# A Mamba-2 scan on one core: channel-major products within a chunk, token-major state part

**Trace summary.** How to read it: one execution, slowest core, us unless ns; L and a number is a source line. 1 busy time by engine, 2 the same in 40 slices (tenths; PEclk the granted TensorE clock), 3 DMA queues, 4 the chain that set the end, 5 groups by cost and what they waited for, 6 DMA issues and landing times.

```text
span 2337.3 us, 35150 instructions
## 1 busy us (share of the span) xinstructions
PE 2242.7 (96%) x14625; PEld 2154.8 (92%) x14625; DVE 1287.3 (55%) x2021; ACT 702.0 (30%) x1220; POOL 849.9 (36%) x437
## 2 busy tenths in 40 slices
PE   7999999999999999999999999999999999999997
PEld 7989999999999999999889889989988998899987
DVE  4655455323232327444785783776487467774456
ACT  4522011000000004223446442335235224342235
POOL 0014344333334435332114543453444444343321
PEclk9999999999999999999999999999999999999999
DMA  7641111111111113343212421332242124143332
GB/s 236 206 132 45 50 44 50 37 47 52 45 45 45 45 45 118 120 136 127 65 39 82 136 71 48 91 108 71 61 124 75 47 74 123 40 132 115 130 127 91
DMA packets 256711, 202.98 MB, mean 87 GB/s; under 512 B 7483, under 2 KB 239627, under 8 KB 255541
## 3 DMA queue, kind: packets, MB, share of 16 engines
q1 hardware_dynamic: 206302, 128.81, 19.0%
q10 hardware_dynamic: 50279, 72.35, 9.4%
HBM read 180.68 MB, written 21.14 MB: 86 GB/s over the span
## 4 chain that ended last, share of the span: by engine, by line
PE 76%; DVE 12%; ACT 6%; DMA 3%; issue 3%; POOL 1%; ACTq 0%; DVEq 0%; SPq 0%; POOLq 0%
PE acc L803 43%; PE acc L832 11%; PE acc L1100 5%; PE acc L860 2%; PE acc L996 2%; PE acc L1247 2%; PE acc L1396 1%; DVE bc L2506 1%; DMA w_raw<-in_w_xa_k 1%; PE acc L1214 1%; PE acc L1046 1%; PE M L1228 1%; PE acc L1152 1%; PE acc L1389 1%; PE acc L1401 1%
## 5 line engine op out<-in xcount | busy, mean ns | idle before, releaser
L666 POOL TENSOR_TENSOR w_hi<-w_raw,zero 128x1024 fp32r<-128x1024 f32 x147 | 289.5, 1970 | 1150.6 <-PE acc L803 804.9
L803 PE MATMUL acc<-h_hi,w_hi 128*128 128x344 f32 x2472 | 553.4, 332 | 10.4 <-DVE q_lo L2351 4.3
L803 PE MATMUL acc<-h_lo,w_hi 128*128 128x344 f32 x2472 | 526.9, 322 | 0.0
L803 PE MATMUL acc<-h_hi,w_lo 128*128 128x344 f32 x2472 | 524.7, 321 | 0.0
L803 PEld LDWEIGHTS acc<-h_hi,w_hi 128*128 128x128 f32 x2472 | 414.3, 190 | 33.3 <-issue 24.6
L803 PEld LDWEIGHTS acc<-h_lo,w_hi 128*128 128x128 f32 x2472 | 419.9, 190 | 0.0
L803 PEld LDWEIGHTS acc<-h_hi,w_lo 128*128 128x128 f32 x2472 | 415.1, 189 | 0.0
L669 POOL TENSOR_TENSOR w_lo<-w_raw,w_hi 128x1024 fp32r<-128x1024 f32 x147 | 391.4, 2662 | 11.5
L2204 DVE TENSOR_TENSOR x<-acc,x 128x1032 f32<-128x1032 f32 x144 | 177.1, 1232 | 279.8 <-PE acc L832 217.4
L2506 DVE SCALAR_TENSOR_TENSOR xb<-raw,prm,xb 128x1024 f32<-128x1024 f32 x48 | 95.9, 1999 | 112.2 <-ACT xb L1875 111.0
L1902 ACT ACTIVATE dec<-dec,acs_p 128x128 f32<-128x128 f32 x256 | 78.1, 388 | 52.7 <-DMA dec<-acs_rows 52.7
(11 more groups left out here) (386 smaller groups left out, 3972.6 us busy)
## 6 DMA issues: line engine op xcount, KB each, us to landing
w_raw<-in_w_in_even SPq DMA_DIRECT2D x48, 512.0 KB, 3.8
w_raw<-in_w_in_odd SPq DMA_DIRECT2D x41, 512.0 KB, 3.9
cache<-in_cache_mem_k ACTq DMA_DIRECT2D x16, 1024.0 KB, 7.9
cache<-in_cache_mem_v ACTq DMA_DIRECT2D x16, 1024.0 KB, 5.2
dec<-acs_rows ACTq DMA_DIRECT2D x32, 512.0 KB, 4.8
w_raw<-in_w_xa_k SPq DMA_DIRECT2D x16, 512.0 KB, 5.4
w_raw<-in_w_xa_v SPq DMA_DIRECT2D x16, 512.0 KB, 4.1
w_raw<-in_w_out_even SPq DMA_DIRECT2D x16, 512.0 KB, 3.6
```

Of the source, the lines that this page charges most:

```text
L666: pool.tensor_tensor(hi, raw_ap, zcol.to_broadcast([P, width]), ALU.add).then_inc(w_hi_done, 1)
L803: ins = pe.matmul(acc[a][:, n * 512:n * 512 + CH], wt[:, s, w], mv[:, k, n * CH:(n + 1) * CH], start=(k == 0 and j == 0), stop=(k == KT - ...
```

**Timings so far.**

| what | value |
|---|---|
| time, median of 3 runs | 2335.88 us |
| profiled execution, its own time | 2339.14 us |
| span of its trace | 2337.3 us |
| PE busy | 2242.7 us (96%) |
| PEld busy | 2154.8 us (92%) |
| DVE busy | 1287.3 us (55%) |
| ACT busy | 702.0 us (30%) |
| POOL busy | 849.9 us (36%) |
| granted TensorE clock | 0.99 |

**Task.**

```python
def ssd_scan(x, dt, A, Bm, Cm, s0):
    ...
    a_cs = jnp.cumsum(dt * A, axis=2)
    xdt = x * dt[..., None]
    seg = a_cs[:, :, :, None] - a_cs[:, :, None, :]
    decay = jnp.exp(jnp.where(causal, seg, -jnp.inf))
    cb = jnp.einsum('bclgn,bcsgn->bclsg', Cm, Bm)
    y_diag = jnp.einsum('bclsge,bcsgep->bclgep', cb[..., None] * decay, xdt)
    to_end = jnp.exp(a_cs[:, :, -1:] - a_cs)
    chunk_states = jnp.einsum('bcsgn,bcsgep->bcgepn', Bm, xdt * to_end[..., None])
    chunk_decay = jnp.exp(a_cs[:, :, -1])
    ...                       # s = chunk_decay * s + chunk_states, one chunk after the other
    y_off = jnp.einsum('bclgn,bcgepn->bclgep', Cm, s_in) * jnp.exp(a_cs)[..., None]
    y = (y_diag + y_off).reshape((b, L) + x.shape[3:])
    return y, s_fin

# in mamba2_mixer
    y = y + d_skip.astype(f32).reshape(G, E)[..., None] * xs
    yg = y.reshape(b, L, G, E * P) * jax.nn.silu(z.astype(f32)).reshape(b, L, G, E * P)
```

**Change tried.** Products within a chunk: xdt becomes the stationary operand (128x64 for a head) and the masked decay the moving one (128x128), so that the result has channels on partitions; head e goes to partitions 0 to 63 for even e, 64 to 127 for odd e. VectorE adds this result and the skip term into xb straight from PSUM. The state part alone stays on token rows, is turned by TensorE, and is then added into xb by one more VectorE instruction. TensorE's diagonal products wait for the read of the previous chunk's (`ydiag_added`). On ScalarE, the decays of chunk c+2 are made in iteration c (before: c+1), their loads are issued one chunk further ahead, and the first gate tile is taken out before the first copy of B. On VectorE the state part's scaling is moved ahead of the next chunk's scalings of x.

```diff
@@ chunk_diag (TensorE)
                     pe.wait_ge(xdt_ready, m + 1)
+                    if c:
+                        pe.wait_ge(ydiag_added, m)
                     for e in range(E):
-                        ins = pe.matmul(acc[1][:, e * 64:(e + 1) * 64], dec[m % 3][:, e, :], xdt[:, c % 2, e * 64:(e + 1) * 64],
-                                        start=True, stop=True)
+                        half = slice(64 * (e % 2), 64 * (e % 2) + 64)
+                        ins = pe.matmul(acc[1][half, e // 2 * P:(e // 2 + 1) * P], xdt[:, c % 2, e * 64:(e + 1) * 64], dec[m % 3][:, e, :],
+                                        start=e < 2, stop=e >= E - 2)
                     ins.then_inc(ydiag_done, 1)
@@ end of a group (TensorE)
-                pe.wait_ge(ynat_ready, 8 * g + 8)
+                pe.wait_ge(ydiag_added, 8 * g + 8)
@@ ssm_group (ScalarE)
+                def chunk_parts(c):
+                    b_natural(c)
+
...
-                b_natural(0)
                 z_in(0, 1, ACT.Silu)
+                chunk_parts(0)
                 for c in range(TT):
-                    if 2 <= c < TT - 1:
-                        decays(g, c + 1)
                     if c < TT - 1:
-                        b_natural(c + 1)
+                        chunk_parts(c + 1)
                     if 1 <= c < TT - 2:
-                        act.wait_ge(ydiag_done, TT * g + c)
-                        decay_load(g, c + 2)
+                        decays(g, c + 2)
+                    if c < TT - 3:
+                        act.wait_ge(ydiag_done, TT * g + c + 1)
+                        decay_load(g, c + 3)
                     if c == 2:
                         z_in(1, 0, ACT.Copy)
@@ ssm_group (VectorE)
-                    if c < TT - 1:
-                        x_dt(c + 1)
-                        x_end(c + 1)
                     if c:
                         dve.wait_ge(y_turned, m)
                     else:
                         dve.wait_ge(s_stored, 16 * g + 1)
                     dve.wait_ge(yoff_done, m + 1)
-                    step(dve.tensor_tensor(v8(y_nat[:, :]), v8(acc[1][:, 1024:1536]), per_head(acs_e, c), ALU.mult))
+                    dve.tensor_tensor(v8(y_nat[:, :]), v8(acc[1][:, 1024:1536]), per_head(acs_e, c), ALU.mult).then_inc(ynat_ready, 1)
+                    if c < TT - 1:
+                        x_dt(c + 1)
+                        x_end(c + 1)
                     dve.tensor_tensor(v8(S[:, :]), v8(S[:, :]), per_head(cdec, c), ALU.mult).then_inc(s_decayed, 1)
                     if c < TT - 1:
                         decay_cb(c + 1)
                     dve.wait_ge(ydiag_done, m + 1)
-                    dve.tensor_tensor(y_nat[:, :], acc[1][:, 0:512], y_nat[:, :], ALU.add).then_inc(ynat_ready, 1)
+                    for i in range(XT):
+                        ins = dve.scalar_tensor_tensor(out=xb[:, i, cs], in0=xb[:, i, cs], scalar=dsk[:, XT * g + i:XT * g + i + 1],
+                                                       in1=acc[1][:, i * P:(i + 1) * P], op0=ALU.mult, op1=ALU.add)
+                    ins.then_inc(ydiag_added, 1)
                     dve.wait_ge(s_done, m + 1)
                     dve.wait_ge(s_decayed, m + 1)
                     dve.tensor_tensor(S[:, :], acc[1][:, 512:1024], S[:, :], ALU.add).then_inc(s_ready, 1)
                     dve.wait_ge(y_turned, m + 1)
-                    for i in range(XT):
-                        ins = dve.scalar_tensor_tensor(out=xb[:, i, cs], in0=xb[:, i, cs], scalar=dsk[:, XT * g + i:XT * g + i + 1],
-                                                       in1=M0[:, i * P:(i + 1) * P], op0=ALU.mult, op1=ALU.add)
-                    ins.then_inc(y_back, 1)
+                    dve.wait_ge(ydiag_added, m + 1)
+                    dve.tensor_tensor(xb[:, :, cs], xb[:, :, cs], M0[:, :].rearrange("p (i l) -> p i l", i=XT), ALU.add).then_inc(y_back, 1)
                     sample(c)
```

More of the change, by code:

```diff
@@ L456, in build @@
         ynat_ready = sem("ynat_ready")
+        ydiag_added = sem("ydiag_added")
         yoff_done = sem("yoff_done")
```

**Estimate beforehand.** The prediction took TensorE (96% busy) to bound the kernel, so only its work or waits count. From 2335.9 us it took 15 us of waits and 12 us of products, giving 2309 us, range 2293 to 2327.

**Outcome.** Change in run time: -1.3%.

The kernel after the change takes 2305.89 us (median of 4 runs, 2304.53 to 2307.00); the kernel before it, on the same chip, 2336.76 us (4 runs, 2335.83 to 2339.41). The ratio is 0.9866, with a 95% interval of 0.9849 to 0.9883: 30.9 us less.

The account below looks back on a forecast made before the run.

Parts of the forecast that it names:

- The halves may overlap, 0.6 us per chunk, 19 us, of which 12 us count: Diagonal products: neighbouring heads in different column halves overlap, saving 0.6 us in each of 32 chunks; somewhat likelier than not.
- in series nothing is gained: Diagonal products: a 128-column float32 matmul is also near 110 ns, against 108 ns per record before, so without overlap no gain.
- Some comes back as waits for VectorE: Scan: of the products' 19 us only 12 us count, as VectorE is busy over 7 us per chunk.
- 15 of 19.7 us of TensorE's waits go: Scan: waits of 11.7 us for y's sum, 5.2 us for an accumulator, 2.8 us for xb; 15 us expected to go.
- The gate is taken out before B is copied: Head of a group: earlier gate removal helps cut TensorE's waits, 5.2 us of them for ScalarE to free an accumulator.
- The way to a slower kernel: Entering and leaving half-width form costs TensorE 0.5 us per chunk, its wait merely moves to VectorE: about 2345 us; slower 0.05.
- The range's lower end: Whole kernel: 2293 us, taking full overlap of the column halves and nearly all waits gone.

**Why the prediction was right, and where its terms were off.**

Forecast were 2309 us, 15 us from waits and 12 us from products; measured were 2305.9 us, 30.9 us less than before. The direction and the two causes were right. Counted in the forecast's own terms, the traces give 12.3 us for products (19.2 us on TensorE less 6.9 us of new waits for VectorE) and 15.9 us for waits (18.3 us gone less 2.4 us of new ones); what the sum left out is 3.2 us at a lower granted clock. This adds up to 31.4 us, from one execution of each kernel.

The main cause of the outcome has two parts of comparable size: ScalarE's new order, and the products with channels on partitions in alternating column halves (even heads on partitions 0 to 63, odd heads on 64 to 127), of which only the state part is still turned. Steps measured one on top of the other: with ScalarE's new order alone the kernel before got 13.6 us faster, from 2337.19 to 2323.55 us; with the new products added, but the heads of one half in a row, it took 2314.21 us, 9.3 us less; with the halves alternating 2305.89 us, 8.3 us less again. The other way round, with everything but ScalarE's order the kernel took 2319.38 us, 17.8 us faster than before. 13.6 and 17.8 us are together 31.4 us, so within the few microseconds of the runs' spread the two parts add up. VectorE's new order is no part of it: with the order of before put back the whole change took 2307.06 us, 1.2 us more and within the spread.

The middle 9.3 us were not taken apart by a run. The traces show that 0.11 us per chunk on TensorE, 3.5 us, is part of it (2.08 us from the last fill to the state product, against 2.19); most of the rest is the 3.6 us and 2.7 us of waits for y and for xb that ScalarE's order alone leaves and the new products do not have, less 1.3 us of new waits for the state's sum.

Step by step:

- "The halves may overlap, 0.6 us per chunk, 19 us, of which 12 us count": right in mechanism and size (2.19 to 1.59 us from the last fill to the state product, times 32 is 19.2 us, and 12.3 us after the new waits). Overlap was shown by the order of the heads alone: alternating, the records start in pairs 5 to 8 ns apart, one in each half as their order says; with one half in a row, the second half starts 0.49 us after the first. Either half alone takes about 109 ns per record, so the forecast's "in series nothing is gained" fits too. The Trainium skill, page TensorEngine Tiling (Array Packing), section Performance Considerations, names just this step, to swap stationary and streaming operand where the streamed size is 64 and to use two column tiles. The trace agrees: on average 108 ns per record before, 55 ns after.
- "Some comes back as waits for VectorE": right. The wait for the state's sum is 6.9 us, against the 7 us that the forecast took off, and between the fifth and the sixth chunk only 0.15 us is saved. The trace points to GpSimd: VectorE's step for the sample's 8 tokens waits 10.6 us in the scan for GpSimd's state update, against 5.2 us before. This was not tried on the chip. The lines of the kernel after, timeline:

```profile
1516.24 1.12 DVE L2594 CUSTOM_DVE_ANT_0 bx<-st,bcs 128x128 f32<-128x128 f32 x1 [1.95 <-POOL st L745]
...
1523.52 0.68 DVE L2637 TENSOR_TENSOR S<-acc,S 128x512 f32<-128x512 f32 x1
...
1524.35 1.10 PE L1390 MATMUL acc<-S,bc 128*128 128x512 f32 x2 [1.31 <-DVE S L2637]
```

- "15 of 19.7 us of TensorE's waits go": of these three waits 18.3 us went, but 6.9 and 2.4 us of new ones came, so the sum of all five fell by 9.0 us (by 15.9 us without the 6.9 us that the forecast counts with the products). The step gave two reasons for the waits for y, the transposes' need of the sum and the late decays; 8.1 of their 11.7 us were waits for decays made too late, and went with ScalarE's order alone.
- "The gate is taken out before B is copied" was given a share and is worth nothing visible: with only the decays moved, the kernel before was 13.5 us faster, with both parts of ScalarE's order 13.6 us. The wait for the gate tile fell from 5.2 to 1.4 us, and 2.4 us for the masked decays took its place.
- The sum left out what the last pause of a group, the wait for y before its eighth chunk, cost beyond itself. Stretches of the kernel before, from the seventh to the eighth chunk's products in the second, third and last group (busy us of PE, PEld, DVE, ACT and POOL; then the granted clock, DMA share and GB/s):

```profile
1546.10:1557.95 11.85, 9.82 (x62) 8.58 (x61) 7.25 (x20) 6.62 (x13) 9.24 (x8) 1.00 0.33 99
1755.48:1768.91 13.43, 11.40 (x62) 9.88 (x61) 7.24 (x20) 6.62 (x13) 10.26 (x8) 0.87 0.29 86
1967.00:1980.50 13.50, 11.47 (x63) 9.68 (x62) 7.63 (x19) 6.10 (x12) 5.08 (x5) 0.87 0.43 119
```

  In all three TensorE had paused for 2.03 us (the first group, with 11.86 us, is like the second); in two of them the granted clock was at half behind it, 0.50 in the third group from 1764 to 1767 us, and the same work took 1.6 us more. With ScalarE's new order on the kernel before, the pause is gone and the stretch takes 9.61 to 9.63 us in all four groups. So in this execution the late decays cost 2.2 us in four groups and 1.6 us more in two, 12.1 us of the 13.5 measured.
- The way to a slower kernel, a cost of 0.5 us for entering and leaving the half-width form, was priced near: weight loads stand still 0.21 and 0.17 us in each chunk. It is paid out of a larger saving.
- The range's lower end was called full overlap and nearly all waits. These terms give 2335.9 - 19 - 19.7 = 2297 us, so the 2293 us lay a few microseconds beyond them.

**What to carry to other kernels.**

Where a matmul streams 64 columns against a 128-wide stationary operand, swap the operands and let neighbouring products alternate between the column halves; the order of issue matters, for the same products with the heads of one half in a row took 8.3 us more. Before a wait is put down to the data's layout, follow the chain behind its releaser: here most of the wait for y came from ScalarE doing the gate's SiLU before the decays. And a wait that shrinks in the list is a gain only if nothing else ends the same idle time a moment later.

**What the runs showed of the hardware.**

- Float32 products with a 128x64 load and 128 moving columns ran in both column halves at the same time: the records started in pairs 5 to 8 ns apart, and the next pair about 109 ns later, 55 ns per record on average. With four products in a row on one half they formed two strings, each again with about 109 ns between its records, the second starting 0.49 us after the first, 87 ns per record on average. That a string is a half is read from the order and the starts; the trace does not name the halves. The form of before, with a 128-wide load and 64 moving columns, ran at 108 ns.
- Going into the half-width form and out of it left the weight loads idle for 0.21 (or 0.22) and 0.17 us, in all 32 chunks; before the change there is no such gap at these places. The Trainium skill, page TensorEngine Tiling (Array Packing), section Tiling Modes, says that a change of mode drains the engine. The trace agrees.
- A pause of TensorE of 2.03 us in an otherwise busy stretch was followed by a fall from 2.4 to 1.2 GHz (granted clock 1.00 to 0.50) in two of the four groups and by none in the others; behind the fall 344-column records ran about 285 ns apart, against 157 ns.
